# Attention stage of a two-layer decoder: fewer merge steps in the first tiles, softmax division on POOL, memory norm later in the mixer

## The edit

`vo` and the copies of its result yield after four products instead of after each, so that the first two iterations have two such steps and the prompt 86 steps in all. The multiplication of P by the reciprocal row sum moves from VectorE's `share` to POOL's `normalise`; the exponential gets a wait for it. POOL's row norms for the feed-forward are interleaved with it by iteration. `behind` puts the memory's norm after the first eight of the twelve steps of the mixer's last group, on four engines.

```diff
+def behind(a, na, b, nb, skip):
+    for _ in range(skip):
+        next(a)
+    merge(a, na - skip, b, nb)
...
-        NATT, NATS = 98, 87
+        NATT, NATS = 86, 87
...
@@ pe_att
                     for q in range(8):
                         vo(8 * t + q)
-                        yield
+                        if q % 4 == 3:
+                            yield
...
@@ act_att
                 e.wait_ge(s_nm, u + 1)
+                if u >= 2:
+                    e.wait_ge(s_pn, u - 1)
                 for hh in range(2):
...
                                      func=AF.Copy).then_inc(s_bev[hf], 1)
-                        yield
+                        if q % 4 == 3:
+                            yield
...
@@ dve_att, share
                 e.reciprocal(out=sms[:, u % 4, 2, :], in_=sms[:, u % 4, 1, :]).then_inc(s_rc, 1)
-                e.wait_ge(s_rc, u + 1)
-                if hp == 0 and t >= 2:
-                    e.wait_ge(s_pTf, 16 * l + t - 1)
-                for hh in range(2):
-                    ins = e.tensor_scalar(out=Pn[:, t % 2, 2 * hp + hh, :], in0=Pun[:, hp, hh, :],
-                                          scalar1=sms[:, u % 4, 2, hh:hh + 1], scalar2=None, op0=ALU.mult)
-                ins.then_inc(s_pn, 1)
...
-                    for q in range(8):
+                    for q in range(2):
                         yield
...
@@ pool_att
+            def normalise(t, hp):
+                u = 2 * (16 * l + t) + hp
+                e.wait_ge(s_rc, u + 1)
+                if hp == 0 and t >= 2:
+                    e.wait_ge(s_pTf, 16 * l + t - 1)
+                for hh in range(2):
+                    ins = e.tensor_scalar(out=Pn[:, t % 2, 2 * hp + hh, :], in0=Pun[:, hp, hh, :],
+                                          scalar1=sms[:, u % 4, 2, hh:hh + 1], scalar2=None, op0=ALU.mult)
+                ins.then_inc(s_pn, 1)
+
             APOOL.inc(e.memset(att_s[:], 0.0), l, "attz")
-            for t in SQ[4:-1]:
-                pool_rstd(e, l * N_PER + N_ATT + t, 128 if t < 32 else R)
-                if t == 15:
+            for t in range(18):
+                if t < 16:
+                    normalise(t, 0)
+                    normalise(t, 1)
+                if t + 4 < 16:
+                    pool_rstd(e, l * N_PER + N_ATT + t + 4, 128)
+                if t == 11:
                     e.wait_ge(APE.sem, APE.at(l, "hq1"))
                     for c in range(2):
                         load_up(e, l, c)
+                if t >= 3:
+                    pool_rstd(e, l * N_PER + N_FFN + t - 3, 128)
+            pool_rstd(e, l * N_PER + N_FFN + 16, R)
...
@@ pe_program, and likewise act_, dve_ and pool_program
-                        merge(pe_mixB(e, l, g), 12, pe_memn(e, l), 2)
+                        behind(pe_mixB(e, l, g), 12, pe_memn(e, l), 2, 8)
```

More of the change, by code:

```diff
@@ L2254, in act_program @@
                     else:
-                        merge(act_mixB(e, l, g), 12, act_memn(e, l), 2)
+                        behind(act_mixB(e, l, g), 12, act_memn(e, l), 2, 8)
                 act_mix_end(e, l)
@@ L2286, in dve_program @@
                     else:
-                        merge(dve_mixB(e, l, g), 12, dve_memn(e, l), 2)
+                        behind(dve_mixB(e, l, g), 12, dve_memn(e, l), 2, 8)
                 dve_mix_end(e, l)
@@ L2314, in pool_program @@
                     else:
-                        merge(pool_mixB(e, l, g), 12, pool_memn(e, l), 2)
+                        behind(pool_mixB(e, l, g), 12, pool_memn(e, l), 2, 8)
                 pool_smp_rows(e, l)
```

## The computation

```python
x = x + concat(gmlp, mlstm) @ w_out                    # the mixer
mk, mv = rmsnorm(mem) @ w_ck, rmsnorm(mem) @ w_cv      # 256 memory tokens; samples read a cache instead
hq = (rmsnorm(x) @ w_cq).reshape(B, S, 4, 256)
sc = einsum('bshd,bmhd->bhsm', hq, mk) * 256 ** -0.5
p = softmax(sc)
att = einsum('bhsm,bmhd->bshd', p, mv)
x = x + att @ w_co
x = x + square(relu(rmsnorm(x) @ w_up)) @ w_down
```

## Where the time went without the edit

| what | value |
| --- | --- |
| median of 3 runs | 2330.46 us |
| profiled execution: its own time, span | 2318.28 us, 2316.7 us |
| TensorE matmul busy (PE) | 1950.2 us, 84% |
| VectorE busy (DVE) | 1069.4 us, 46% |
| ScalarE busy (ACT) | 911.0 us, 39% |
| POOL busy | 644.9 us, 28% |
| POOL tensor_scalar at line 1117, 128x256 f32 from bf16, mean of 64 | 1,098 ns |

### Its profile

The page is one execution under the profiler, slowest core; times in us unless marked ns, Lnnn a source line. Parts: engine busy times, 40 slices in busy tenths (PEclk is TensorE's granted clock), DMA queues, the critical chain, the costliest instruction groups (busy, mean ns, idle before and its releaser), DMA issues.

```text
span 2316.7 us, 38011 instructions; the slowest of 8 cores (2294.8 to 2316.7 us)
## 1 busy us (share of the span) xinstructions
PE 1950.2 (84%) x12578; PEld 1047.6 (45%) x12578; DVE 1069.4 (46%) x2500; ACT 911.0 (39%) x2030; POOL 644.9 (28%) x918
## 2 busy tenths in 40 slices
PE   3698984658889999999958898765689999999998
PEld 2465652323435454545435565422244454545453
DVE  2478774439643303030236878643595513030306
ACT  2566652336545020202026766524465530203033
POOL 3234331001116151514123334210011351515052
PEclk9799986779999999999978999877799999999999
DMA  9300027848566040401071000576777611212103
GB/s 214 67 2 1 2 49 136 194 143 282 188 168 100 1 73 1 73 1 19 1 105 22 1 2 1 110 129 145 237 244 207 154 35 27 47 23 51 19 1 147
DMA packets 120777, 198.15 MB, mean 86 GB/s; under 512 B 11110, under 2 KB 73510, under 8 KB 120588
## 3 DMA queue, kind: packets, MB, share of 16 engines
q0 software_dynamic: 49120, 63.74, 18.2%
q1 hardware_dynamic: 69164, 127.79, 17.6%
q10 hardware_dynamic: 2304, 4.20, 0.6%
HBM read 237.54 MB, written 22.04 MB: 112 GB/s over the span
## 4 chain that ended last, share of the span: by engine, by line
PE 61%; DVE 14%; DMA 10%; issue 7%; ACT 4%; POOL 2%; another core or an unknown queue 1%; ACTq 0%; DVEq 0%; SPq 0%; POOLq 0%
PE PS L2099 20%; PE PS L2084 19%; PE PS L721 5%; DVE KV L1955 3%; DMA Win<-w_in 3%; PE PS L1697 2%; DVE hn L499 2%; PE PS L1671 2%; DMA qb<-hqd 2%; DMA C_s<-C0b 2%; DMA C_s<-C0a 1%; PE PS L574 1%; ACT hct L846 1%; PE PS L1773 1%; DMA KV<-cv 1%
## 5 line engine op out<-in xcount | busy, mean ns | idle before, releaser
L2155 DVE TENSOR_TENSOR xP<-PS,xP 128x512 f32<-128x512 f32 x256 | 176.9, 691 | 682.8 <-PE PS L2099 682.8
L2099 PE MATMUL PS<-Wdn,aT 128*128 128x512 bf16 (+1 forms) x2176 | 471.7, 379 | 15.1 <-POOL aT L2204 15.1
L2084 PE MATMUL PS<-hfT,Wup 128*128 128x416 bf16 (+1 forms) x2560 | 456.1, 340 | 1.9 <-ACT hfT L2060 1.9
L2119 ACT ACTIVATE rl<-PS 128x416 f32<-128x416 f32 (+1 forms) x320 | 164.8, 515 | 639.6 <-PE PS L2084 637.2
L2084 PEld LDWEIGHTS PS<-hfT,Wup 128*128 128x128 bf16 x2560 | 249.8, 98 | 198.1 <-issue 8.3
L2204 POOL TENSOR_TENSOR aT<-rl 128x416 bf16<-128x416 f32 (+1 forms) x320 | 296.6, 930 | 151.8 <-ACT rl L2119 151.7
L2099 PEld LDWEIGHTS PS<-Wdn,aT 128*128 128x128 bf16 (+1 forms) x2176 | 210.7, 97 | 275.3 <-issue 21.4
L721 PE MATMUL PS<-Wout,hT 128*128 128x512 bf16 x512 | 144.2, 434 | 0.0
L491 POOL TENSOR_SCALAR nsta<-nsta 128x1 f32<-128x1 f32 (+1 forms) x66 | 16.9, 256 | 414.5 <-ACT sqj L486 252.6
L574 PE MATMUL PS<-hT,Win 128*128 128x256 bf16 x1024 | 122.9, 277 | 8.4 <-ACT cacc L771 5.9
L509 PE MATMUL PS<-identb,hn 128*128 128x128 bf16 (+1 forms) x576 | 59.3, 229 | 83.1 <-DVE hn L499 43.4
(11 more groups left out here) (326 smaller groups left out, 2752.7 us busy)
## 6 DMA issues: line engine op xcount, KB each, us to landing
KV<-ck SPq DMA_DIRECT2D x32, 1024.0 KB, 8.4
KV<-cv SPq DMA_DIRECT2D x32, 1024.0 KB, 6.7
qb<-hqd SPq DMA_DIRECT2D x32, 512.0 KB, 6.0
Wup<-w_up POOLq DMA_DIRECT2D x16, 1024.0 KB, 10.7
Wdn<-w_down POOLq DMA_DIRECT2D x16, 1024.0 KB, 15.9
xP<-xp SPq DMA_DIRECT2D x8, 1024.0 KB, 18.8
Win<-w_in POOLq DMA_DIRECT2D x8, 1024.0 KB, 30.1
y_p<-yo SPq DMA_DIRECT2D x16, 512.0 KB, 2.6
```

The lines of the kernel that those rows point to most:

```text
L2084: ins = e.matmul(ps[:, 0:t1 - t0], lhsT=Wup[:, c % 3, kk, fc * 128:(fc + 1) * 128], rhs=hfT[:, kk, t0:t1], start=kk == 0, stop=kk == 7)
L2099: ins = e.matmul(ps[0:rows, :], lhsT=aT[:, fc, j * 128:j * 128 + rows], rhs=Wdn[:, (2 * fq + fc // 4) % 3, fc % 4, hf * 512:(hf + 1) * 512 ...
L2119: e.activation(out=rl[:, q % 2, 0:t1 - t0], in_=PS[:, i % 6, 0:t1 - t0], func=AF.Relu).then_inc(s_ff[i % 6], 1)
L2155: e.tensor_tensor(out=xv, in0=PS[0:ffn_rows(j), i % 6, :], in1=xv, op=ALU.add).then_inc(s_ff[i % 6], 1)
```

## Measured

The edit hardly moved the run time (-0.29%).

| | before | after |
| --- | --- | --- |
| median of 20 runs each | 2333.64 us | 2327.34 us |
| ratio after / before | | 0.9971, 95% interval 0.9958 to 0.9983 |
| profiled execution: its own time, span | 2318.28 us, 2316.7 us | 2326.06 us, 2324.5 us |

The gain is 0.29%, some 7 us, where 2278 us had been forecast. Runs in which the cores of a die showed a lower clock count in the two medians and in no other comparison. The two profiles are of different cores (0 before, 3 after), whose attention stages of layer 0 begin at 485.6 and 484.7 us of their spans, so the times of the stage can be laid side by side. The gain itself can't be read from the two spans: the profiled execution of the kernel before (2318.3 us) is quicker than all of its 20 measured runs, that of the kernel after lies near its median.

A forecast was written before the change was run, and what follows sets the result against it. Attention was taken as bound first by VectorE and the samples' transfers, later by TensorE; 40 us from spreading plus 16 from the norm made 56, less some 4 for transfer waits: 2278 us, range 2248 to 2318.

The forecast's parts named there:

- 20 us a layer to spreading the samples' steps evenly over the attention stage: Attention stage: sixteen iterations of 9.0 us from 523 end near 667 against 688, about 20 us a layer, 40 in all.
- The first two iterations take 50 us because 22 of the samples' steps fall into them; spread evenly, 18 us a layer are saved.: Start of layer 0's attention: spreading 22 of 87 samples' steps to 5.06 an iteration brings tile 0's add 18 us earlier.
- 523: Layer 0's attention: tile 0's add near 523 us, two iterations of about 10 us after the qb transfer at 502.
- A later iteration loses 1.4 us of division and gains 0.7 us of products; sixteen at 9.0 us end the stage near 667.: Later attention iterations: some 8.5 us while keys last, then 9.2 as TensorE binds; end near 667 against 688.
- Some 4 us for more waiting on transfers.: Deduction from the 56 us sum: the samples' bytes stay while their time shrinks, costing some 4 us.
- The memory's norm held TensorE for 23.4 us; 16 us are gained behind eight scan steps.: Mixer's last group, two layers: behind eight scan steps the memory's load has landed, so 16 of 23.4 us are gained.
- The slower rival, POOL late for the transposes: Attention: POOL's 4.4 us division delays transposes, 2.5 us a tile, 32 tiles cost 80 us, near 2358 us; slower 0.05.
- the 1.1 us of the forecast: POOL in attention: four divisions of about 1.1 us each fit the iteration beside two norms.

## Looking back

### Why the prediction was wrong

**The main cause.** The forecast gave 20 us a layer to spreading the samples' steps evenly over the attention stage; the stage became 2.4 and 0.3 us shorter in the profiled runs. It is two parts with different limits: the keys' part, from the samples' first query projection to the transpose of their scores, and the values' part, from the first to the last of their value matmuls. The even spread moved an iteration of the prompt from the values' part into the keys' part, which had little room for it. While the keys last, VectorE is busy (29.1 and 29.4 us of 30 in two stretches after the change), with TensorE close behind (27.9 and 26.4); while the values last, TensorE and the values' transfers set the pace. With the spread alone (V w_co in two merge steps a tile instead of eight, all else as before) the keys' part grew by 7 us a layer (107.7 to 114.6, 106.8 to 114.3), the values' part fell by 4 (70.0 to 65.5, 68.2 to 64.4), and the kernel was 0.30% slower (0.05 to 0.55). The division on POOL alone made it 0.42% faster (0.18 to 0.66), the norm's later place alone changed nothing that can be measured (0.9991, 0.9959 to 1.0023). The three add up to about 5 us of gain; the whole change measured 7. How the 7 us of the longer keys' part divide between VectorE and TensorE is not shown.

**"The first two iterations take 50 us because 22 of the samples' steps fall into them; spread evenly, 18 us a layer are saved."** This is the step that failed. The samples' steps were not what made those iterations long: with the spread alone they fell from 20 to 11 by the step counts (not from 22), and the prompt's first output came 2 us sooner, not 18. They were mostly products that VectorE has to make anyhow, made while TensorE prepared V w_co; moved out, they had to be made in later iterations, where VectorE had little room. The add of tile 0 also lies in the third iteration, not at the end of the second: it came at 534 us, not 523, against 541 before. And the sharpest sign: with the samples' products begun eight steps later still, TensorE's wait at the start fell from 14.7 to 6.2 us and the first output came 6 us sooner, but the keys' part took 116.0 instead of 108.8 us and the kernel was 0.5% slower than the whole change. The wait at the start of the stage, taken away like this, paid nothing, because the stage ends by the samples' own sequence; no run takes it away and leaves that sequence where it was.

**"A later iteration loses 1.4 us of division and gains 0.7 us of products; sixteen at 9.0 us end the stage near 667."** The sign of the first half was right: the division alone shortened the keys' part by 3.9 and 3.7 us. But the sum counted iterations and took no notice of the samples' 87 steps, of which 50 come before the first value can be used, VectorE's products among them; spreading evenly let one more iteration of the prompt pass with them (9.7 instead of 8.7, by the step counts). The 0.7 us was only the price of more products in an iteration; the price of one more iteration in the keys' part was left out. Products also ran slower beside POOL, 442 against 418 ns: 3 us a layer.

**"Some 4 us for more waiting on transfers."** Too little, and in the wrong place. The values' part, from which an iteration of about 9 us went away, gave 4 back with the spread alone. With half the bytes of the values loaded in the whole change it fell by another 4.9 and 3.6 us and TensorE's wait for them from 5.4 to 0.7 us. That the transfers hold it in part is shown; how much of the missing 5 us they explain is only bounded by this.

**"The memory's norm held TensorE for 23.4 us; 16 us are gained behind eight scan steps."** The memory's load had landed, as forecast, and the wait did fall to 9.0 us. But it had been put down to the norm because the norm came last: the scan's own waits stood behind it and took over (from 7.3 to 14.4 us in layer 0's last group, 19.5 and 18.9 us with the norm's). The scan then ended 9 us sooner, and the projection took 19 us instead of 8.3, cut in three by scales that stand behind its adds on VectorE, and in its first piece at the lower clock level (a granted clock of 0.50). The mixer grew by 2.4 us in layer 0, in every profiled kernel with the norm moved.

**The slower rival, POOL late for the transposes**, did not come: in the whole change TensorE waited 1.9 us for P in layer 0, though a division took 1.04 us, close to the 1.1 us of the forecast. A close second limit was shown as well: with half the columns in every product VectorE's work fell by 17.7 us in layer 0, and the keys' part only by 4.7 and 6.3 us in the two layers, since waits for query transfers and scores filled 15 us. A gain on VectorE here was worth about a third of its size.

### What to carry to other kernels

Work that fills a stretch in which another engine waits is not waste: before spreading it, ask which engine it will meet where it goes, and cut the stage by what it consumes (here keys, then values) to price each part by its own limit. A wait named in the trace can be the last of several; the gain from removing it is then its distance to the next one, and a sum of the waits over all awaited things, before and after, shows it (here 19.5 and 18.9 us). When two streams are merged in proportion, a change of the step counts moves the point at which one stream's phase ends in the other, and that point has a price of its own.

### What the runs showed of the hardware

VectorE's products (two inputs, both in SBUF) and POOL's divisions slow each other, by a little. In VectorE's timeline of the whole change a product starts every 0.35 us, and while POOL divides (507.90 to 512.51) every third one takes 0.2 us more; its mean over the stage is 442 ns, against 418 ns in the kernel before:

```profile
508.03 0.42 DVE L1959 SCALAR_TENSOR_TENSOR KV<-KV,qb 128x256 f32<-128x256 f32 x1
...
508.38 0.61 DVE L1959 SCALAR_TENSOR_TENSOR KV<-KV,qb 128x256 f32<-128x256 f32 x1
...
508.92 0.41 DVE L1959 SCALAR_TENSOR_TENSOR KV<-KV,qb 128x256 f32<-128x256 f32 x1
```

POOL pays more. Its timeline shows four divisions beside products,

```profile
507.90 4.61 POOL L1997 TENSOR_SCALAR Pn<-Pun,sms 128x256 bf16<-128x256 f32 x4 [22.85 <-DVE sms L1912]
```

and four in the values' part, where VectorE makes no products:

```profile
611.31 3.63 POOL L1997 TENSOR_SCALAR Pn<-Pun,sms 128x256 bf16<-128x256 f32 x4 [8.91 <-DVE sms L1912]
```

The Trainium skill, page "SBUF — State Buffer", section "Who interferes with whom", says that a VectorE instruction with two SBUF inputs contends with a GpSimd instruction that reads SBUF, and its section "SBUF: two separate sides" says that whichever of the two starts first has the shared ports for its whole instruction while the other is blocked. This case's trace agrees that the pair contends and not that it blocks wholly: a division takes 0.9 us by itself, and no product in the rows above is held for longer than 0.2 us; the measurement decides.
